# Hybrid mixer layer: order of VectorE's steps in the heads, and who splits the merge's weights

### Which function is being tuned?

```python
# A. bidirectional gated recurrence, per head, chunkwise (final_state gives s0 from the context)
scores = einsum('bhtd,bhsd,bhtsd->bhts', qc, kc, exp(rel))
o      = einsum('bhts,bhsv->bhtv', scores, vc) + einsum('bhtd,bhdv->bhtv', qc * exp(b), state)
state  = exp(b_end)[..., None] * state + einsum('bhsd,bhsv->bhdv', kc * exp(b_end - b), vc)
# B. merge of the two branches, and the modulation rows
y_a = o_gated @ w_a                      # (1024 x 1024) @ (1024 x 1024)
y_b = pool_branch(...) @ w_b             # (1024 x 512)  @ (512 x 1024)
y   = sigmoid(z_a) * y_a + sigmoid(z_b) * y_b
mod = silu(c) @ w_mod + b_mod            # six groups of 1024 columns; four of them are made in the merge
```

### What does the change do?

In the heads, p stands ahead of t at each level, and the copy of the context's start state (s0) stands behind level 3 and no longer behind level 0. In the merge, ScalarE makes the weights' heads with a Copy activation and GpSimd makes only the tails; the loads of w_mod go from ScalarE's DMA queue to SyncE's, the first pair ahead of the w_out loads.

```diff
@@ heads
+    S0_AT = 3
-        level_steps = [[f"{s}{l}" for s in ("k", "q", "t", "p")] for l in range(LEVELS)]
+        level_steps = [[f"{s}{l}" for s in ("k", "q", "p", "t")] for l in range(LEVELS)]
...
+                if l == 0:
+                    v.wait_ge(act_r.sem, act_r.after(h, "diag"))
                 v.tensor_tensor(pair_ap(q2, l, 0), pair_ap(q2, l, 0), total_ap(src, l, width, 1, 1, 0), ALU.mult).then_inc(v_r.sem, 1)
                 dst, dwidth = tot[(l + 1) % 2], T if l % 2 else T // 2
-                if l == 0:
-                    v.wait_ge(act_r.sem, act_r.after(h, "diag"))
-                else:
-                    done(h, f"p{l - 1}")
+                for b in range(2):
+                    last = v.copy_predicated(scores[:, 4 * b:4 * b + 4, :], masks[:, l:l + 1, :].broadcast_to([P, 4, P]), ps_x[:, 4 * b:4 * b + 4, :])
+                last.then_inc(v_r.sem, 1)
                 v.tensor_tensor(bass.AP(dst, 0, [[2 * dwidth, P], [n // 2, 2], [1, n // 2]]),
                                 bass.AP(src, 0, [[2 * width, P], [n, 2], [2, n // 2]]),
                                 bass.AP(src, 1, [[2 * width, P], [n, 2], [2, n // 2]]), ALU.mult).then_inc(v_r.sem, 1)
-                for b in range(2):
-                    last = v.copy_predicated(scores[:, 4 * b:4 * b + 4, :], masks[:, l:l + 1, :].broadcast_to([P, 4, P]), ps_x[:, 4 * b:4 * b + 4, :])
-                last.then_inc(v_r.sem, 1)
...
                 silu(h, "g1", og_gate)
-                v.wait_ge(pe_r.sem, pe_r.after(h, "s0"))
-                v.tensor_copy(state[:, 0, 0, :], ps_w[:, 4, :])
-                v.tensor_copy(state[:, 1, NC - 1, :], ps_w[:, 5, :]).then_inc(v_r.sem, 1)
                 for l in range(1, LEVELS):
                     level(h, l)
+                    if l == S0_AT:
+                        v.wait_ge(pe_r.sem, pe_r.after(h, "s0"))
+                        v.tensor_copy(state[:, 0, 0, :], ps_w[:, 4, :])
+                        v.tensor_copy(state[:, 1, NC - 1, :], ps_w[:, 5, :]).then_inc(v_r.sem, 1)
@@ merge, SyncE
+            def load_modulation(j, i):
+                for slot, group, part in ((0, 3 + i, "c"), (1, 2 + 3 * i, "r")):
+                    at = group * D + j * MC if isinstance(j, int) else sp.snap(group * D + j * MC)
+                    sp.wait_ge(v_mod.sem, v_mod.after(2 * j + i - 1, f"{part}{KT - 1}"))
+                    sp.dma_start(w_mod[slot], mod_columns[:, :, bass.ds(at, MC)]).then_inc(s_mod[slot], 16)
...
             sp.wait_ge(v_in, KA)
+            load_modulation(0, 0)
...
                 if not last:
                     load_block(2 * j + i + 1, 1 - i)
+                load_modulation(j, i)
                 load_gates(2 * j + i)
@@ merge, GpSimd
-            def split_block(m, i, landed):
+            def split_tail(m, i):
                 for part, lo, hi in PARTS:
-                    pool.wait_ge(pe_m.sem, pe_m.after(m - 1, part))
-                    pool.tensor_tensor(w_head[:, lo:hi], w_raw[:, i, lo:hi], zero[:].unsqueeze(2).broadcast_to([P, hi - lo, P]),
-                                       ALU.add).then_inc(pool_w.sem, 1)
-                    pool.wait_ge(pool_w.sem, pool_w.after(m, "head_" + part))
+                    pool.wait_ge(act_w.sem, act_w.after(m, part))
                     pool.tensor_tensor(w_tail[:, lo:hi], w_raw[:, i, lo:hi], w_head[:, lo:hi].bitcast(F32),
                                        ALU.subtract).then_inc(pool_w.sem, 1)
@@ merge, ScalarE
+            def split_head(m, slot, parts=PARTS):
+                for part, lo, hi in parts:
...
+                    act.wait_ge(pe_m.sem, pe_m.after(m - 1, part))
+                    act.wait_ge(pool_w.sem, pool_w.after(m - 1, part))
+                    act.activation(w_head[:, lo:hi], w_raw[:, slot, lo:hi], ACT.Copy).then_inc(act_w.sem, 1)
+            split_head(0, 0, PARTS[:1])
             for i, k in enumerate(ORDER):
+                if i == KA - KT:
+                    split_head(0, 0, PARTS[1:])
                 act.wait_ge(s_in[i % STAGES], 16 * (i // STAGES + 1))
                 act.activation(in_head[:, k, :], landing[i % STAGES], ACT.Copy).then_inc(act_in, 1)
...
-            act.wait_ge(v_in, KA)
-            for m in range(KT):
-                load_modulation(m // 2, m % 2)
+            for m in range(1, KT):
+                split_head(m, m % 2)
```

More of the change, by code:

```diff
@@ L716, in phase_heads @@
         v_p = Steps(ctx, nc, "h_v_p", ["f0", "f1", "keys", "queries", "ksum", "fc0", "fc1", "reach", "kc", "krc"])
-        level_steps = [[f"{s}{l}" for s in ("k", "q", "t", "p")] for l in range(LEVELS)]
-        v_r = Steps(ctx, nc, "h_v_r", level_steps[0] + ["s0"] + sum(level_steps[1:], []) +
+        level_steps = [[f"{s}{l}" for s in ("k", "q", "p", "t")] for l in range(LEVELS)]
+        v_r = Steps(ctx, nc, "h_v_r", sum(level_steps[:S0_AT + 1], []) + ["s0"] + sum(level_steps[S0_AT + 1:], []) +
                     [f"sf{c}" for c in range(NC - 1)] + [f"sb{c}" for c in range(NC - 1)] + ["mean", "out"])
@@ L1235, in phase_merge @@
         gate = sb("gate", [P, 2, T])
-        zero = sb("zero", [P, 1])
         ones = sb("ones", [P, P])
@@ L1247, in phase_merge @@
         v_in = sem("v_in_tail")
-        pool_set = sem("pool_set")
         s_first = sem("first_b_landed")
         s_mod = [sem(f"mod_landed{i}") for i in range(2)]
-        s_bias = sem("bias_landed")
+        s_bias = sem("rows_cleared_bias_landed")
         pe_sum = sem("pe_modulation_summed")
-        pool_w = Steps(ctx, nc, "m_pool_w", ["head_b", "tail_b", "head_a", "tail_a"])
+        act_w = Steps(ctx, nc, "m_act_w", ["b", "a"])
+        pool_w = Steps(ctx, nc, "m_pool_w", ["b", "a"])
         pe_m = Steps(ctx, nc, "m_pe", ["b", "a"])
@@ L1273, in load_part @@
                 if not (isinstance(m, int) and m < 2):
-                    sp.wait_ge(pool_w.sem, pool_w.after(m - 2, "head_a" if part == "b" else "tail_a"))
+                    sp.wait_ge(pool_w.sem, pool_w.after(m - 2, part))
                 landed = s_first if isinstance(m, int) and m == 0 and part == "b" else s_w[slot]
@@ L1303, in _ @@
                     load_block(1, 1)
-            sp.wait_ge(pool_set, 3)
+            sp.wait_ge(s_bias, 2)
             sp.dma_start(gates[0:1, 0, :], dram["b_mod"][0:1, 2 * D:3 * D]).then_inc(s_bias, 16)
@@ L1328, in _ @@
             pool.sem_inc(pool_w.sem, pool_w.credit)
[L1329 to L1332, removed]
-            def split_block(m, i, landed):
-                for part, lo, hi in PARTS:
[L1336 to L1339, removed]
-                    pool.wait_ge(pe_m.sem, pe_m.after(m - 1, part))
-                    pool.tensor_tensor(w_head[:, lo:hi], w_raw[:, i, lo:hi], zero[:].unsqueeze(2).broadcast_to([P, hi - lo, P]),
-                                       ALU.add).then_inc(pool_w.sem, 1)
-                    pool.wait_ge(pool_w.sem, pool_w.after(m, "head_" + part))
+            pool.memset(ones[:], 1.0).then_inc(s_bias, 1)
+            pool.memset(gates[:], 0.0).then_inc(s_bias, 1)
+            def split_tail(m, i):
+                for part, lo, hi in PARTS:
+                    pool.wait_ge(act_w.sem, act_w.after(m, part))
                     pool.tensor_tensor(w_tail[:, lo:hi], w_raw[:, i, lo:hi], w_head[:, lo:hi].bitcast(F32),
                                        ALU.subtract).then_inc(pool_w.sem, 1)
-            split_block(0, 0, 16)
-            split_block(1, 1, 32)
-            with pool.Fori(1, KT // 2) as j:
+            with pool.Fori(0, KT // 2) as j:
                 for i in range(2):
-                    split_block(2 * j + i, i, 32 * j + 16 * (i + 1))
+                    split_tail(2 * j + i, i)
         @block.tensor
@@ L1358, in branch @@
                 lo, hi, ps = (0, KT, ps_a) if part == "a" else (KT, KA, ps_b)
-                pe.wait_ge(pool_w.sem, pool_w.after(m, "tail_" + part))
+                pe.wait_ge(pool_w.sem, pool_w.after(m, part))
                 if not first:
@@ L1378, in _ @@
                         branch(2 * j + i, i, part, False)
-            pe.wait_ge(pool_set, 3)
+            pe.wait_ge(s_bias, 2)
             pe.wait_ge(v_mod.sem, v_mod.after(KT - 1, f"r{KT - 1}"))
@@ L1393, in _ @@
         def _(act):
+            act.sem_inc(act_w.sem, act_w.credit)
+            def split_head(m, slot, parts=PARTS):
+                for part, lo, hi in parts:
+                    if m == 0 and part == "b":
+                        act.wait_ge(s_first, 16)
+                    else:
+                        act.wait_ge(s_w[slot], 32 * (m // 2) + 16 * (slot + 1))
+                    act.wait_ge(pe_m.sem, pe_m.after(m - 1, part))
+                    act.wait_ge(pool_w.sem, pool_w.after(m - 1, part))
+                    act.activation(w_head[:, lo:hi], w_raw[:, slot, lo:hi], ACT.Copy).then_inc(act_w.sem, 1)
+            split_head(0, 0, PARTS[:1])
             for i, k in enumerate(ORDER):
+                if i == KA - KT:
+                    split_head(0, 0, PARTS[1:])
```

(7 more changed lines are left out.)

### What did one profiled run look like?

How to read it: one execution, slowest core, us unless ns; L and a number is a source line. 1 busy time by engine, 2 the same in 40 slices (tenths; PEclk the granted TensorE clock), 3 DMA queues, 4 the chain that set the end, 5 groups by cost and what they waited for, 6 DMA issues and landing times. The chain is left out here.

```text
span 1963.5 us, 30617 instructions
## 1 busy us (share of the span) xinstructions
PE 1789.5 (91%) x11779; PEld 1477.0 (75%) x11779; DVE 1338.0 (68%) x1423; ACT 757.1 (39%) x917; POOL 670.2 (34%) x387
## 2 busy tenths in 40 slices
PE   5999999999999999999969979934899999999996
PEld 3788787888888787878757768833788787887883
DVE  5780027475664747475638984585899999999986
ACT  5100112323231323223230005441776777777763
POOL 2344334335251615335324410023043243332423
PEclk8999999999999999999989999966999999999998
DMA  9223310101111101111148753242999999999996
GB/s 321 95 86 107 106 43 23 34 31 53 32 32 32 43 21 43 32 32 54 39 170 284 230 204 114 97 194 74 382 375 380 391 380 383 390 372 393 381 353 222
DMA packets 173007, 345.02 MB, mean 176 GB/s; under 512 B 9143, under 2 KB 99996, under 8 KB 172830
## 3 DMA queue, kind: packets, MB, share of 16 engines
q1 hardware_dynamic: 143924, 286.04, 39.7%
q10 hardware_dynamic: 24570, 42.06, 6.0%
q0 software_dynamic: 4464, 16.25, 3.2%
HBM read 309.20 MB, written 35.13 MB: 175 GB/s over the span
## 5 line engine op out<-in xcount | busy, mean ns | idle before, releaser
L2175 DVE TENSOR_TENSOR e_w_tail<-e_w_raw,e_w_head 128x2048 fp32r<-128x2048 f32 x122 | 272.6, 2286 | 8.4 <-ACT e_w_head L2082 8.4
L2082 ACT ACTIVATE e_w_head<-e_w_raw 128x2048 fp32r<-128x2048 f32 x128 | 236.3, 1903 | 16.5 <-DMA e_w_raw<-in_w_e_gate 8.8
L86 PE MATMUL h_ps_z<-ux_head,h_w_head 128*128 128x512 f32 (+1 forms) x560 | 209.4, 374 | 0.0
L87 PE MATMUL h_ps_z<-ux_tail,h_w_head 128*128 128x512 f32 (+1 forms) x560 | 204.7, 365 | 0.0
L88 PE MATMUL h_ps_z<-ux_head,h_w_tail 128*128 128x512 f32 (+1 forms) x560 | 204.6, 365 | 0.0
L1980 POOL TENSOR_TENSOR e_settled<-e_zero_u 128x1 uint32<-128x1 uint32 x15 | 123.9, 8259 | 227.9 <-DVE e_rows L2214 227.9
L2180 DVE TENSOR_TENSOR e_w_tail<-e_w_raw,e_w_head 128x2048 fp32r<-128x2048 f32 x64 | 143.7, 2290 | 8.2 <-ACT e_w_head L2088 8.2
L763 POOL TENSOR_TENSOR h_w_head<-h_w_raw,h_zeros 128x512 fp32r<-128x512 f32 x54 | 63.7, 1180 | 243.0 <-PE h_ps_z L88 239.8
L86 PE MATMUL h_ps_z<-ux_head,first_head 128*128 128x512 f32 (+1 forms) x352 | 135.1, 384 | 4.8 <-DVEq L1061 4.8
L88 PE MATMUL h_ps_z<-ux_head,first_tail 128*128 128x512 f32 (+1 forms) x352 | 131.4, 373 | 0.0
L87 PE MATMUL h_ps_z<-ux_tail,first_head 128*128 128x512 f32 (+1 forms) x352 | 131.2, 373 | 0.0
(11 more groups left out here) (318 smaller groups left out, 4387.9 us busy)
## 6 DMA issues: line engine op xcount, KB each, us to landing
e_w_raw<-in_w_e_gate SPq DMA_DIRECT2D x64, 1024.0 KB, 10.0
e_w_raw<-in_w_e_up SPq DMA_DIRECT2D x64, 1024.0 KB, 7.4
e_w_raw<-in_w_e_down SPq DMA_DIRECT2D x64, 1024.0 KB, 6.9
stage<-in_w_mod ACTq DMA_DIRECT2D x16, 1024.0 KB, 5.4
h_w_raw<-in_w_in SPq DMA_DIRECT2D x54, 256.0 KB, 3.1
first_raw<-in_w_in SPq DMA_DIRECT2D x36, 256.0 KB, 2.8
wmod<-in_w_mod SPq DMA_DIRECT2D x8, 1024.0 KB, 9.8
m_gate<-scr_gates SPq DMA_DIRECT2D x16, 512.0 KB, 4.4
```

Of the source, the lines that this page charges most:

```text
L86: pe.matmul(out, w[0], x[0], start=start, stop=False)
L87: pe.matmul(out, w[0], x[1], start=False, stop=False)
L2082: act.activation(w_head[:, n % SPLIT], w_raw[:, n % RAW], ACT.Copy).then_inc(act_gu.sem, 1)
L2175: v.tensor_tensor(w_tail[:, n % SPLIT], w_raw[:, n % RAW], w_head[:, n % SPLIT].bitcast(F32), ALU.subtract).then_inc(v_gu.sem, 1)
```

### What were the times without the change?

| what | value |
|---|---|
| time, median of 3 (lowest to highest) | 1967.49 us (1966.54 to 1968.73) |
| profiled execution | 1965.31 us, span 1963.5 us |
| busy share of the span: PE, DVE, ACT, POOL | 91%, 68%, 39%, 34% |
| heads, 900 to 950 us: busy PE, DVE, ACT, POOL | 47.56, 38.28, 16.79, 29.76 us |
| merge, 1100 to 1150 us: busy PE, DVE, ACT, POOL | 49.03, 48.11, 0.00, 19.48 us; clock 1.00, DMA share 0.68 |
| end of merge, 1150 to 1200 us: the same | 38.73, 33.46, 15.57, 0.65 us; clock 0.86, DMA share 0.47 |
| TensorE's waits for p (h_ps_x after h_scores), 200 to 960 us | 13.1 us in 17 waits, the longest 1.1 us |
| VectorE's sums y in the merge, starts | 1040.97, 1073.05, 1089.94, 1106.87, 1123.90, 1140.77, 1156.08, 1167.67 us |
| ScalarE's last evictions of the merge (gate_rows) | 1169.11 and 1170.82 us; VectorE's shift row at 1174.50 us |

### Did it help?

New time over old: 0.9947, so faster.

The changed kernel took 1957.75 us (median of five, 1955.11 to 1958.70), the kernel before 1966.54 us beside it; the ratio is 0.9947 with a 95% interval of 0.9931 to 0.9963. That is about 9 us less, inside the range forecast, but little more than half of the 15.5 us of its sum. Two stretches changed, one each way. All times in this table are read from the two profiled executions (span 1963.5 us before, 1955.9 us after). The seven levels of head 0 run from about 303 us on and so lie in the first row; the second row holds those of the other seven heads.

The account below looks back on a forecast made before the run. The prediction took VectorE to set the pace in heads and merge, slowed in the merge by GpSimd. Its terms, 11.5 (closing sums) + 2 (clock) + 2 (heads), sum to 15.5 us less: 1952 us, range 1943 to 1961 us.

Parts of the forecast that it names:

- The merge ends with VectorE: Merge: VectorE's sums, 16.9 us apart, end it; 2 us or more a block come back, leaving TensorE the limit.
- The closing sums start 11.5 us sooner: End of the merge: TensorE's closing sums start near 1154 instead of 1165.4 us, 11.5 us less.
- Without the idle gap the clock may hold: Closing sums of the merge: without TensorE's idle gap the clock may hold, another 1 to 3 us, 2 in the sum.
- The first block's w_mod: Merge: the first block's modulation weights, loaded earlier, also bring VectorE forward; no size given.
- an earlier p moves the wait to the task: Heads: p one t earlier moves TensorE's wait, 13.1 us in all for p, to the task waiting for the silu.
- The start-state copies: Heads: the two start-state copies, 0.5 us a head, leave the tight stretch; 2 us less for eight heads.
- the heads' term: Heads: 2 us less over eight heads, counted from the start-state copies alone.
- The way to slower: Silu delays three tasks a head by up to 0.5 us, loads starve VectorE 1 us a block: about 1975 us; slower 0.03.
- Later phases only shift: After the merge: later phases only move in time; no gain or loss counted.
- the merge's term: Merge: 11.5 us from the earlier closing sums plus 2 us from the clock, 13.5 us less.

### Why was the prediction right in the merge and wrong in the heads?

The main cause of the measured gain: in the merge, VectorE set the pace, and it was slowed by GpSimd's work beside it. With the weights' heads made by ScalarE instead of GpSimd, the merge took 150.7 us for 164.0 us. Giving GpSimd copies of the same size back, with everything else as changed, put VectorE's sums 16.9 us apart again, lengthened the merge by 7.6 us against a trace of the changed kernel taken beside it (152.8 to 160.4 us; 9.7 us against the first trace) and took the kernel from 1955.60 to 1970.07 us. Moving the w_mod loads alone, with GpSimd's work as before, left the merge at 164.0 us and the time at 1967.05 us beside 1969.12 us. No run gave the heads to ScalarE with the loads where they were, so what the loads add once GpSimd is relieved isn't shown.

What took part of the gain away: in the heads phase VectorE now copies a level's products out of PSUM (p) before it makes the next level's totals (t), and with this order that phase took 4.4 us longer (654.8 for 650.4 us). With the merge's change alone it took 650.4 us and the kernel 1954.36 us.

Point by point:

- *The merge ends with VectorE, ten microseconds behind TensorE; with GpSimd relieved TensorE becomes the limit.* Right. VectorE's sums came 13.9, 13.7 and 11.6 us apart in blocks 2 to 4 of the changed kernel, then 15.1 and twice 16.3 us, the last two at TensorE's pace of 16.3 us a block. I had said 15 us: 3 to 5 us a block came back, and I had counted on 2.
- *The closing sums start 11.5 us sooner.* Right: from the merge's first load to TensorE's first closing product it was 154.8 us before (1165.36 less 1010.52) and 143.4 us after (1158.42 less 1015.05). In a second trace of the changed kernel it was 144.7 us. Before, these products waited for VectorE's last weighing step; after, they follow TensorE's own last block.
- *Without the idle gap the clock may hold, 2 us.* Borne out in one trace, less in another. Before, TensorE stood still for 6.7 us and the granted clock in the 10 us after it was 0.81; after, it is 1.00 from 1158 to 1166 us. From the first closing product to the shift row it took 9.1 us before and 7.3 us after. But in the second trace of the changed kernel, without a gap as well, the granted clock was 0.88 and the stretch took 8.0 us; with GpSimd's copies, after a gap of 3.35 us, it was 1.00 and 7.4 us. So the missing gap alone doesn't settle the clock; the term is 1.1 to 1.8 us.
- *The first block's w_mod (the modulation weights), loaded earlier, brings VectorE forward as well.* Wrong by itself: with the loads moved alone, the second sum came 62.4 us into the merge, 62.5 us before, since the weighing starts sooner only to meet GpSimd's splits. With the whole change it came at 58.0 us (59.5 us in the second trace). It cost the forecast nothing, since I had given it no term.
- *In the heads an earlier p moves the wait to the task that waits for the silu.* Right as a mechanism. TensorE's 13.1 us of waits for p became 17.0 us of waits for silus, those 3.9 us more being most of what the heads lost. With the silu put between p and t, the heads took 644.9 us and the kernel 1946.85 us.
- *The start-state copies, 0.5 us a head, leave the tight stretch: 2 us less.* This is the step that failed, twice. The copy's place is worth nothing: with t ahead of p and the copy late, the heads took 650.6 us, for 650.4 us with both as before, since VectorE then waits there for TensorE's level instead. And the sum took it for granted that swapping p and t leaves their lengths alone. It does not. Behind p, t of level 0 falls on GpSimd's next split and takes 2.0 us for 1.2 us in each of the eight heads, and the silu and TensorE's task wait behind it. That the order costs the time is shown by the run with t put back; that it is GpSimd's split that lengthens t is read from the timelines, since no run took GpSimd out of the heads. So the heads' term was +4.4 us and not -2 us.
- *The way to slower: the silu, no longer beside a level, delays three tasks a head, and the w_mod loads starve VectorE in the merge; 1975 us.* The first half came about, and my sum had no term for it. The second did not: VectorE waited 5.5 us for w_mod in all, for 7.1 us before. The 1975 us doesn't follow from the prices given either: three tasks in eight heads at up to 0.5 us and eight blocks at 1 us are up to 20 us, not 7.5.
- *Later phases only shift.* Nearly: from the merge's end to the end of the span 789.0 us before, 790.2 us after. I have no cause for that 1.2 us; in the six other traces this stretch took 789.2 to 791.1 us.

The sum so: -13.3 in the merge (forecast -13.5), +4.4 in the heads (forecast -2), +1.3 in the rest, which is the 7.6 us between the two spans; the medians of the five runs lie 8.8 us apart. The time fell inside the range of 1943 to 1961 us although the heads' term had the wrong sign: the merge's term was met, and the range was wide enough for the 6.4 us by which the heads' was off. The same reasoning from rows was used well in the merge, where I counted GpSimd's work as a cost to VectorE, and left out in the heads, where the same two engines meet. The timeline of GpSimd at level 0 of one head, ahead of the prediction, would have shown it: a tail split that takes 1.3 us alone lay there for 6.3 us, held up by k, q and t, and was bound to be followed by the next split as soon as p ran.

### What carries over to other kernels?

When two engines hinder each other, the order of one engine's steps decides which of them are hit. Before swapping two steps, lay the other engine's timeline beside them: here VectorE's instructions that read PSUM ran beside GpSimd at their full speed (1.22 us for an eviction), those that read two SBUF tiles did not (2.0 for 1.2 us), and the swap put the second kind where the first kind had given shelter.

An engine that is idle in a phase (ScalarE in this merge) can pay off not by the work it speeds up, but by the work it takes away from an engine that holds up the pacing one: VectorE's own work in the merge stayed the same, and the merge took 13.3 us less.

If a consumer waits for two results of one engine, making the first sooner moves the wait to the second; put both ahead of what nobody waits for yet. With p and the silu both ahead of t, the kernel took 1946.85 us, the least of all.

### What did the runs show of the hardware?

VectorE and GpSimd held each other up, and how much depended on the kind of VectorE's instruction. A 128x256 tensor_scalar from SBUF took 0.35 us alone and 1.99 us beside a split, 2.48 us at the worst; eight dependent scalar_tensor_tensor steps with two SBUF inputs 4.12 us alone and 9.42 us beside two copies and two tails of GpSimd; a 128x1024 product or sum of two SBUF tiles 1.2 us alone, up to 3.4 us beside a split. The merge's evictions with one PSUM and one SBUF input took 1.21 to 1.23 us throughout. GpSimd suffers too: a 128x512 tail took 1.27 us alone and 6.31 us while VectorE ran three two-input steps in a row. In the profile the one that is held up shows as a long instruction, not as idle time before it.

The Trainium skill, page SBUF — State Buffer, section Who interferes with whom, says that whichever issues first has the shared ports for its whole instruction and the other "fully blocks". The 0.8 us by which t grew with 0.93 us of a split left at its start, and the 0.2 us with 0.32 us left (with the silu put ahead of t), agree with that. The 6.31 us tail does not show it so cleanly: two of the three products that ran beside it were long as well (2.91 and 2.27 us for 1.2 us), so there both sides lost at once.

The stretch ahead of head 0's first level, the same code in all kernels, varied: that level began between 300.8 and 305.2 us. A difference of a few microseconds between two single profiled executions is therefore better read from one stretch than from the span.
